# One block for the new tokens' dilated attention, convolution norm and merging, with cached keys multiplied on TensorE in column quarters

**Trace summary.** How to read it: one execution, slowest core, us unless ns; L and a number is a source line. 1 busy time by engine, 2 the same in 40 slices (tenths; PEclk the granted TensorE clock), 3 DMA queues, 4 the chain that set the end, 5 groups by cost and what they waited for, 6 DMA issues and landing times. The chain is left out here.

```text
span 3671.4 us, 48370 instructions
## 1 busy us (share of the span) xinstructions
PE 3136.7 (85%) x19788; PEld 2899.6 (79%) x19788; DVE 1733.5 (47%) x2444; ACT 899.3 (24%) x1400; POOL 116.8 (3%) x49
## 2 busy tenths in 40 slices
PE   6899785339999999997699665559998999999999
PEld 5898674229999999997499554536657999999998
DVE  3399245444332332342799697453324333233333
ACT  3155143003320111122211230235512321111110
POOL 0021100000000000000022000000000000000000
PEclk8999887659999999998699755779988999999999
DMA  4336312542111111112111000022173111111111
GB/s 135 115 125 240 97 46 85 170 85 96 46 46 46 46 42 45 46 46 78 33 46 46 7 1 25 23 99 76 38 228 123 46 43 43 46 45 47 46 43 67
DMA packets 304504, 257.23 MB, mean 70 GB/s; under 512 B 31313, under 2 KB 279218, under 8 KB 303322
## 3 DMA queue, kind: packets, MB, share of 16 engines
q1 hardware_dynamic: 292465, 222.49, 20.3%
q10 hardware_dynamic: 11914, 33.05, 2.6%
HBM read 226.72 MB, written 62.64 MB: 79 GB/s over the span
## 5 line engine op out<-in xcount | busy, mean ns | idle before, releaser
L234 PE MATMUL ps<-h_given,w_parts_given 128*128 128x352 f32 x6048 | 979.8, 324 | 0.0
L234 PEld LDWEIGHTS ps<-h_given,w_parts_given 128*128 128x128 f32 x6048 | 979.0, 188 | 0.0
L234 PE MATMUL ps<-hidden_ffn,w_parts_given 128*128 128x352 f32 x4176 | 683.6, 326 | 24.3 <-DVE w_parts_given L210 24.3
L234 PEld LDWEIGHTS ps<-hidden_ffn,w_parts_given 128*128 128x128 f32 x4176 | 681.7, 190 | 25.1 <-issue 25.0
L210 DVE TENSOR_TENSOR w_parts_given<-w_given,w_parts_given 128x1024 fp32r<-128x1024 f32 (+2 forms) x154 | 181.9, 1181 | 627.6 <-ACT w_parts_given L206 627.6
L206 ACT ACTIVATE w_parts_given<-w_given 128x1024 fp32r<-128x1024 f32 (+2 forms) x154 | 158.0, 1026 | 917.0 <-PE ps L234 870.4
L1523 DVE TENSOR_TENSOR home<-home,ps 128x1056 f32<-128x1056 f32 (+1 forms) x64 | 80.3, 1254 | 431.8 <-PE ps L234 407.2
L234 PE MATMUL ps<-h_given,w_parts_cd 128*128 128x352 f32 x1152 | 189.3, 327 | 9.6 <-POOL w_parts_cd L210 9.6
L234 PEld LDWEIGHTS ps<-h_given,w_parts_cd 128*128 128x128 f32 x1152 | 189.0, 191 | 9.7 <-issue 9.7
L1978 DVE MATCH_REPLACE8 work<-best,work 128x1024 f32<-128x1024 f32 (+2 forms) x192 | 165.4, 863 | 0.0
L1971 DVE MAX8 best<-work 128x8 f32<-128x1024 f32 (+2 forms) x192 | 154.8, 865 | 0.0
(11 more groups left out here) (412 smaller groups left out, 3588.0 us busy)
## 6 DMA issues: line engine op xcount, KB each, us to landing
kv_early<-in_cache_dsa_kv SPq DMA_DIRECT2D x92, 256.0 KB, 3.1
w_given<-in_w_ffn_gate SPq DMA_DIRECT2D x44, 512.0 KB, 3.8
w_given<-in_w_ffn_up SPq DMA_DIRECT2D x44, 512.0 KB, 3.8
w_given<-in_w_ffn_down SPq DMA_DIRECT2D x32, 448.0 KB, 3.9
w_cd<-in_w_in_cd SPq DMA_DIRECT2D x20, 512.0 KB, 3.9
w_qk<-in_w_in_ab SPq DMA_DIRECT2D x18, 512.0 KB, 4.0
kv_late<-in_cache_dsa_kv SPq DMA_DIRECT2D x36, 256.0 KB, 3.1
x_spill<-home SPq DMA_DIRECT2D x2, 4224.0 KB, 13.3
```

Of the source, the lines that this page charges most:

```text
L234: last = pe.matmul(S.ps[:, j * 1536 + at:j * 1536 + at + size], w[:, k, j, :], x[:, k, t:t + size], start=k == 0 and n == 0, stop=k == kt ...
```

**Old kernel.**

- median of 3 runs: 3674.59 us (3671.79 to 3678.98)
- profiled execution, its own time: 3673.23 us
- span in the profile: 3671.4 us, 48370 instructions
- busy: TensorE, VectorE, ScalarE, GpSimd: 3136.7, 1733.5, 899.3, 116.8 us
- granted clock of TensorE, mean: 0.897 of 2.4 GHz
- DMA: 257.23 MB, 70 GB/s in the mean

**Reference program.**

```
for g, (window, dil) in enumerate(zip(WINDOWS, DILATIONS)):
    kv = concatenate([buf, stack([k, v])])
    idx = wb + arange(l_new)[:, None] - dil * arange(window // dil + 1)[None, :]
    sel = kv[:, maximum(idx, 0)]
    s = einsum('nlhd,nlmhd->nhlm', q, sel[:, :, :, 0]) * HEAD_DIM ** -0.5 + bias
    lse = logsumexp(s);  o = exp(s - lse) @ sel[..., 1]
wts = softmax(stack(lses), axis=0)          # over the three groups
b_out = einsum('gnlh,gnlhd->nlhd', wts, stack(outs))
```

**Modification.**

- `dilated_sample` (three blocks) and `combine_last` are replaced by one block, `windows_sample`, which also holds the convolution norm and the merging of the eight prompt tiles.
- Key and value rows of a position come in one transfer (contiguous rows of 2 KB or 8 KB) into tiles of a new class `CachedWindows`. Eighteen such transfers (`load`) are issued on SP's queue in `dilated_prompt`, after the bias tiles and before the first store. Ten more (`load_late`) are issued in the new block, partly into the tile `home`.
- Scores of cached keys: two units are turned on TensorE (four transposes), copied by ScalarE, and multiplied with a stationary operand of 32 columns into two column quarters. There are 28 such banks: 4 of the first group, 8 of the third (two sequences share the 128 partitions), 16 of the second, in this order. The queries are scaled in a constant, the bias and the mask of other sequences are accumulated by products in the same PSUM bank.
- Value products have 32 stationary columns, and follow each other over the four quarters.
- The query rows are no longer written to DRAM; the new tokens' results stay in SBUF and are merged there.
- Merging computes the weights for four tiles together, and reloads the rows of tiles 4 to 7 as tiles 0 to 3 have been mixed.
- The instruction lists are written out by hand: which conv step, which merging step and which copy comes at which bank.

The core of the diff:

```diff
@@ layer0_states
-    for src, dst in ((0, q_rows), (6, k_rows)):
+    for src, dst in ((6, k_rows),):
@@ dilated_prompt, sync
                     sp.dma_start(toep[g][:, 2 * odd:2 * odd + 2, :], ...)
+            cached.load(sp)
             for i, (g, b) in enumerate(blocks):
                 sp.wait_ge(sums_copied, i + 1)
                 ...
                 sp.dma_start(dst, row[:, i % 4, :, :]...).then_inc(stored[i % 4], 16)
+class CachedWindows:
+    def load(self, sp):
+        for n in range(N_SEQ - 1):
+            sp.dma_start(self.unit(0, n, 0), self.rows(0, n)).then_inc(self.landed[0], 16)
+        for n in range(N_SEQ):
+            at = self.AT[2] + n // 2 * 2048
+            sp.dma_start(self.kv[64 * (n % 2):64 * (n % 2) + 64, at:at + 2048], self.rows(2, n)).then_inc(self.landed[2], 16)
+        for n in range(0, N_SEQ - 2, 2):
+            at = self.AT[1] + n // 2 * 2048
+            sp.dma_start(self.kv[:, at:at + 2048], self.rows(1, n)).then_inc(self.landed[1], 16)
+    def load_late(self, sp):
+        sp.dma_start(self.unit(0, N_SEQ - 1, 0), self.rows(0, N_SEQ - 1)).then_inc(self.landed[0], 16)
+        sp.dma_start(self.last[:, 0:2048], self.rows(1, 6)).then_inc(self.last_landed, 16)
+        for n in range(1, N_SEQ, 2):
+            for i in range(2):
+                sp.dma_start(self.S.home[:, n // 2 * 2 + i, 0:1024], self.rows(1, n)[:, i * 1024:(i + 1) * 1024]).then_inc(self.late_landed, 16)
@@ windows_sample, tensor
+            def turn_keys(i):
+                ...
+                if i >= 2:
+                    pe.wait_ge(copied, i - 1)
+                for j, (q, n, l) in enumerate(UNITS[g][b]):
+                    for f in range(2):
+                        last = pe.transpose(k_ps[:, i % 2, at:at + P], cached.unit(g, n, l)[:, f * P:(f + 1) * P], S.ident[:, :])
+            def scores(i):
+                ...
+                pe.wait_ge(copied, i + 1)
+                for f in range(2):
+                    for j, (q, n, l) in enumerate(UNITS[g][b]):
+                        for a in range(2 if g == 2 else 1):
+                            last = pe.matmul(s_ps(g)[32 * q:32 * q + 32, 0:nk], qS[g][:, f, own_columns(g, n + a, l)], kT[:, i % 3, at:at + nk], ...)
+            conv.sums(pe)
+            bias(0)
+            bias(2)
+            turn_keys(0)
+            for i in range(len(banks)):
+                if i == 11:
+                    bias(1)
+                if i + 1 < len(banks):
+                    turn_keys(i + 1)
+                scores(i)
+                if i in (4, 5, 7, 8):
+                    conv.sum_squares(pe, (4, 5, 7, 8).index(i))
+                if i == 9:
+                    turn_probs(0)
+                if i == 13:
+                    weigh_values(0)
+                if i == 25:
+                    turn_probs(2)
+            weigh_values(2)
+            turn_probs(1)
+            for t in range(4):
+                combine.turn(pe, t)
+            weigh_values(1)
+            for t in range(4, QT):
+                combine.turn(pe, t)
@@ windows_sample, vector (after the convolution's scaling and gates)
+            keep_probs(2)
+            maximum(1)
+            for t in range(4):
+                combine.mix(dve, t)
+            own_heads(2)
+            keep_probs(1)
+            combine.weights(dve, 1)
+            combine.normalise(dve, 1)
+            combine.mix(dve, 4)
+            combine.mix(dve, 5)
+            own_heads(1)
+            ...
+            combine.mix(dve, 6)
+            combine.mix(dve, 7)
@@ windows_sample, scalar
+            for i in range(len(banks)):
+                copy_keys(i)
+                if i in (4, 5, 6, 7):
+                    conv.square(act, i - 4)
+                if i == 9:
+                    exponentials(0)
+                if i == 10:
+                    conv.rstds(act)
+                if i == 14:
+                    combine.exponentials(act, 0)
+                if i == 20:
+                    exponentials(2)
+                if i in (21, 22, 24, 25):
+                    conv.sigmoid(act, (21, 22, 24, 25).index(i))
+            exponentials(1)
```

More of the change, by code:

```diff
@@ L1291, in tensor @@
-    def tensor(self, pe):
-        ps, ident = self.S.ps, self.S.ident
-        for i, (t, n) in enumerate(self.tiles):
-            pe.wait_ge(self.mixed, i + 1)
-            if i >= 2:
-                pe.wait_ge(self.kept, i - 1)
-            for f in range(2):
-                last = pe.transpose(ps[:, (i % 2) * BANK + f * P:(i % 2) * BANK + f * P + n], self.b[0:n, i % 2, f * P:(f + 1) * P], ident[0:n, 0:n])
-            last.then_inc(self.turned, 1)
-        pe.wait_ge(self.kept, len(self.tiles))
@@ new lines, in exponentials, with turn @@
+    def exponentials(self, act, batch):
+        act.wait_ge(self.diffed, batch + 1)
+        act.activation(self.e[:, :, :, :], self.e[:, :, :, :], ACT.Exp).then_inc(self.exped, 1)
+    def turn(self, pe, t):
+        pe.wait_ge(self.mixed, t + 1)
+        if t >= 2:
+            pe.wait_ge(self.kept, t - 1)
+        for f in range(2):
+            last = pe.transpose(self.ps[:, t % 2, f * P:(f + 1) * P], self.b[:, t % 2, f * P:(f + 1) * P], self.S.ident[:, :])
+        last.then_inc(self.turned, 1)
@@ L1379, in _ @@
         def _(sp):
-            combine.sync(sp)
-        @block.scalar
-        def _(act):
-            combine.scalar(act)
+            conv.sync(sp)
+            cached.load_late(sp)
+            for t in range(combine.BATCH):
+                combine.load(sp, t)
+            for t in range(combine.BATCH, QT):
+                combine.load(sp, t)
+        @block.gpsimd
+        def _(pool):
+            for tile in (tabr[:, :, :, :], q_first[:, :, :], q_later[:, :, :], pS[2]):
+                pool.memset(tile, 0.0).then_inc(zeroed, 1)
@@ new lines, in turn_keys @@
+            def turn_keys(i):
+                g, b = banks[i]
+                if b == 0:
+                    pe.wait_ge(cached.landed[g], 16 * (3 if g == 1 else N_SEQ))
+                if g == 1 and b == 0:
+                    pe.wait_ge(cached.last_landed, 16)
+                if g == 1 and b == 8:
+                    pe.wait_ge(cached.late_landed, 128)
+                if i >= 2:
+                    pe.wait_ge(copied, i - 1)
+                for j, (q, n, l) in enumerate(UNITS[g][b]):
+                    for f in range(2):
+                        at = (2 * j + f) * P
+                        last = pe.transpose(k_ps[:, i % 2, at:at + P], cached.unit(g, n, l)[:, f * P:(f + 1) * P], S.ident[:, :])
+                last.then_inc(turned, 1)
@@ new lines, in _ @@
+            for g in ORDER[0:2]:
+                tables(g)
+            dve.wait_ge(consts, 96)
+            for g in ORDER:
+                new_queries(g)
+            dve.wait_ge(zeroed, 3)
+            spread_queries(0)
+            spread_queries(2)
+            conv.centre(dve)
+            tables(1)
+            maximum(0)
+            dve.wait_ge(zeroed, 4)
+            keep_probs(0)
+            spread_queries(1)
+            combine.weights(dve, 0)
+            conv.scale(dve, 0)
+            combine.normalise(dve, 0)
@@ new lines, in _ @@
+            maximum(2)
+            for c in range(1, CC):
+                conv.scale(dve, c)
+            own_heads(0)
+            for c in range(CC):
+                conv.gate(dve, c)
+            keep_probs(2)
[8 more added lines that the diff above has]
+            combine.mix(dve, 5)
```

511 lines of the change are left out of this document (295 added, 216 removed).

**After the run.** Run time went down by 3.5%.

The changed kernel takes 3546.88 us (median of 4, 3544.6 to 3551.79), the kernel before 3676.78 (4 runs, 3671.79 to 3680.96): ratio 0.9651, 95% interval 0.9638 to 0.9663, so 129.9 us less. Forecast were 3550 (3528 to 3590) and faster with 0.95. The profiled execution is the longest of the four: 3551.79 us, span 3550.0, 121.4 less than the span of before.

A forecast was written before the change was run, and what follows sets the result against it. Bound: a serial 235.5 us stretch behind the prompt's attention, one engine working while others stand. 235.5 − 94 = 141.5 gained, 18 lost to held stores, 1 gained by queries' rows: 124.5; 3673.2 − 124.5 = 3548.7, predicted 3550, range 3528 to 3590.

The forecast's parts named there:

- Held stores: Prompt's attention: stores queue behind eighteen cached loads on SP's queue, so VectorE's reduction waits once; 18 us lost, ends 0 and 20.
- Loop start: New block: norm's sums of 9.0 us cover constants and tables, then two groups' biases take 3.5; the loop starts at 12.5.
- Bank: New block's loop: four transposes 0.50, four scores 0.41, gap 0.20; 1.1 us a bank, 31 us for 28, ScalarE's copy covered.
- ScalarE's holds: New block's loop: TensorE waits for copies delayed by ScalarE's other work and by VectorE; together 10 us, ends 3 and 18.
- The loop ends at 64.5: New block: start at 12.5, TensorE's 42 us and 10 us of holds; the loop ends at 64.5 us.
- Tail: New block after the loop: VectorE's serial merging, with four mixes at 7.6; 27.5 us, and 2 more for leaving the block.
- Block: The one block for the new tokens takes 94 us, bounds 82 and 112, where 235.5 us stood.
- The clock in the loop: Rival: the clock stays low in the new loop, 34 us more, 3584; chance 0.14.
- quarters overlap: Rival denied this: in the loop pairs of quarters don't overlap, each score costs its 0.2 us alone, 3562; chance 0.10.
- stores were held: Rival denied this: stores aren't held or loads run at full rate; prompt's part 113 us or 9 longer, 3532 to 3541; chance 0.10.
- the order made TensorE wait little: Rival: VectorE's strict queue order in the new block makes TensorE wait more often, 20 us more, 3570; chance 0.09.
- the slower case: Rival: cached loads ahead of the prompt's stores stall 142 us or more, needing 57 GB/s, so all is given back; chance 0.03.

The follow-up runs named there:

- four others: Four kernels with the changed kernel's prompt's block (score order, doubled scores, no turning ahead, four tiles mixed in the loop); that block took 132.3, 132.5, 132.0 and 133.4 us.
- experiment 2: Changed kernel with the eighteen cached loads issued on ScalarE's queue at the prompt's block's start instead of SP's; 3548.03 us (one run).
- experiment 9: Kernel of experiment 1, with SP also waiting for the six constants to land before it issues the ten late loads; 3526.51 us, ratio 0.9605 to before.
- experiment 10: Changed kernel with the edits of experiment 1, Experiment 8 and experiment 9 together; 3516.24 us, ratio 0.9566 to the kernel before.
- experiment 6: Changed kernel with every bank's score products made twice in the same order, output not the reference's; 3556.74 us (one run).
- experiment 7: Changed kernel with the next bank's turning issued behind this bank's scores instead of ahead of them; 3580.24 us (one run).
- Experiment 8: Changed kernel with the merging of the first four prompt tiles moved from the tail into the loop; 3541.87 us, ratio 0.963 to before.
- experiment 1: Changed kernel with the eighteen cached loads issued one behind each of the prompt's attention's first eighteen stores; 3532.39 us, ratio 0.9598 to before.

**Why the prediction was right, point by point.**

- **Held stores: 18 forecast, 22.1 measured in the profiled execution, 18.5 to 19.9 in four others.** Mechanism right. Counted as in the forecast (from the bias tiles' landing less 1.7) the loads took 33.4 us (472.3 to 505.7, which is 507.40 less the store's 1.7) where 35.8 were forecast, the single gap 16.77 where 18.2 were. The rates were 334, 215 to 224 and 419 GB/s where 349 and 195 were taken. The step that was short is the one put in brackets, "TensorE starts again at the low clock": it was left to the upper end, and was 5.3 us here and 1.5 to 3.2 in the others. The Trainium skill's "DMA: Bandwidth & Descriptors", section "Queues, rings and completion order", has each engine take one issuer's descriptors in ring order; the trace agrees for SP's queue (first store issued at 483.15, held past the last load). It is not all: experiment 2 held bias tiles by loads of another queue.
- **Queries' rows: 1 forecast, 0.9 measured** (from the block's first product to the next block's, 26.0 to 25.1).
- **Loop start: 12.5 forecast, 15.2 measured.** A transfer that I had put under the norm's sums, 2 KB of constants on ScalarE's queue issued at 604.42, was wanted at 606 and landed at 613.0. In the meantime SP's queue moved some 2.6 of the 5.5 MB of late loads. I counted the late loads' first user and forgot what they meet. The first user was wrong too: bank 0, not 20, waits for the first of them, the eighth sequence's keys, and bank 12 for the second; both had landed in time. Experiments 9 and 10 start the loop at 11.1 and 13.8 with the constants first.
- **Bank: 1.1 forecast, 1.15 measured,** 0.59 for turning and 0.56 for scores. Experiments 6 and 7 bear out both halves: 0.11 a product and a covered copy. The gaps of 0.17 and 0.20 at the changes between transposes and quarters, in the row of weight loads, are there twice a bank, where one was counted. The Trainium skill's "TensorEngine Tiling (Array Packing)", section "Key Properties", says that such a change drains TensorE. The trace agrees in so far as the gaps stand at those places; weight loads of the norm's sums, where no such change is, have gaps of 0.25 as well, so that a drain makes them is not shown.
- **ScalarE's holds: 10 forecast, 2.8 measured** (TensorE waited three times for a copy, at most 1.33). This is the term that was most mis-sized. I subtracted one bank of cover from each of ScalarE's jobs, but the sums of squares, values and bias products stand beside most of them.
- **The loop ends at 64.5 forecast, 65.2 measured.** That these agree is luck. Errors cancel: 7.2 less of holds stand against 2.7 of late start, 2.7 of low clock at first (27 us at 0.90 are 5.4 at 0.50), 1.4 of banks at 1.15, and 1.1 of smaller terms: sums of squares 7.5 for 7.2, the third bias 2.0 for 1.5, the first group's values 1.6 for 1.3.
- **Tail 27.5 and 2 more forecast, 27.0 with leaving the block measured** (667.3 to 694.33). Four mixes took 7.2 where 7.6 stood, the reload was waited for 2.71, the rest is VectorE in a row. The 32 value products that were to fit between are the second group's, not the third's; they did fit, in 5.6 us. Experiment 8 shows that for the first four mixes it is a tail by order alone.
- **Block 94 forecast, 92.2 measured; sum 124.5 forecast, 121.4 of the profiled span and 129.9 of the medians.** For the profiled execution the forecast was 3548.7 and it took 3551.8: 4 too little for the stall, 2 too much for the block. The median lies 5 lower. The executions that make it were not profiled; a prompt's block as in the four other kernels would make them 2 to 4 us shorter. That 3550 came within 3 us of the median owes something to chance: the loop's errors cancelled, and the stage after 694 varies by up to 8 us from one execution to the next (2850.6 to 2858.5).
- **The rivals.** The clock in the loop was 1.00 from 624 on, but for 0.50 in its first 6 us; quarters overlap (experiment 6); stores were held (experiment 1); the order made TensorE wait little; the slower case needed 57 GB/s and the least in a window of the loads was 215.

**What to carry to other kernels.**

Early loads are free only if nothing urgent is asked for while they run. Count them as a block of time on all DMA engines (bytes by the rate for that shape), and look for each small transfer that falls into it, on whatever queue; then hand them out one at a time behind the urgent ones. A stall of TensorE costs its length and the low clock after it (1.5 to 5.3 us here), and a tail of one engine is worth moving beside a loop in which that engine waits. One trace is one execution: before a few microseconds are given to an edit, look how far the same block varies between traces.

**What the runs showed of the hardware.**

- The rate depends on the shape: 334 GB/s into 128 partitions in rows of 2 KB, 419 in rows of 8 KB, 215 to 224 into 64 partitions (195 in the earlier trace rows), 262 with two such side by side.
- Two kilobytes took 8.6 us to land beside loads of another queue, and 2.5 us when those were held back (experiment 9: issued at 584.62, and SP went on at 587.13).
- After a gap of 16.8 us TensorE had 0.50 for 14 more us though it was busy for 11.7 of them; after gaps of 15.6 to 18.4 in four other executions, for some 5.5 to 7. With 0.69 us of wait in each step of 2.8 it had 0.50 (experiment 7, 652 to 690); the same banks without the wait had 1.00.
- In one quarter, two products in a row cost nothing more, four in a row did (0.66 to 0.89 us for eight), and four in a row more than doubled 16 value products over 256 columns at the same clock (1.9 to 4.6 us).
